# Feed-forward of blocks 1 to 3 as Strassen's seven half-size products, with weight sums made in block 0

## The edit

In block 0 the feed-forward is as before, but for each weight fill POOL now makes four sums and differences of its quarter blocks (SUMS), and SP stores these and three quarter blocks as they are to a table in HBM (`combo`). In blocks 1 to 3 the feed-forward is computed with the Winograd form of Strassen's scheme: the 2x2 blocks are halves of the output, halves of the contracted dimension and the two token tiles, so seven products of half size stand for eight. Their weights come from the table by plain bf16 DMAs on SP, 7168 bytes per partition each; the sums on the activation side (`h_sum`, `f_sum`) and the joining of the products are made by DVE and ACT, with products 1, 6, 7, 4 and 2, 5, 3 gathered in two sets of PSUM banks. `h` is half of the hidden dimension, `g` four of its eight column groups. Buffers are laid out anew over one another, weight slots go from 8 to 6, the norms move to other places in the lists, and the final scaling of a block moves behind the first stage of the next. The core of the diff:

```diff
-NSLOT = 8
+NSLOT = 6
...
+FIRST1 = (2, 1, 5, 3, 6, 7, 4)
+ORDER1 = (2, 1, 5, 6, 3, 7, 4)
+ORDER2 = (1, 6, 7, 2, 4, 5, 3)
+FILL = 3584
+DUO = 1024
+def order1(h, g):
+    return FIRST1 if h == 0 and g == 0 else ORDER1
+def duo1(h, s, p):
+    return h * 56 + (s // 2) * 14 + order1(h, s // 2).index(p) * 2 + s % 2
+def duo2(h, kk, og, p):
+    return h * 56 + 28 + ORDER2.index(p) * 4 + kk * 2 + og
...
-        out += [("wi", i, cg) for cg in (2, 3, 1, 0)]
-        out += [("tap", i, gi) for gi in range(4)]
-        out += [("wo", i, og) for og in range(2)]
-        for q in range(4):
-            out += [("w1", i, q, hg) for hg in range(2)]
-            out += [("w2", i, q, og) for og in range(2)]
+        out += [("wi", i, 2), ("wi", i, 3), ("tap", i, 0), ("tap", i, 1), ("wi", i, 1), ("wi", i, 0),
+                ("tap", i, 2), ("tap", i, 3), ("wo", i, 0), ("wo", i, 1)]
+        if i < NL:
+            for q in range(4):
+                out += [("w1", i, q, hg) for hg in range(2)]
+                out += [("w2", i, q, og) for og in range(2)]
+        else:
+            out += [("combined", i, n) for n in range(32)]
...
+DONE = ((0, 1, 4, 5, 2, 3, 6, 7), (2, 3, 6, 7, 0, 1, 4, 5))
...
+    combo = nc.dram_tensor("combo", [NL, 128, 112 * DUO], BF16, kind="Internal").ap()
...
+    SUMS = FR[:, 8192:16384].rearrange("p (a b c) -> p a b c", a=2, b=4)
+    FQ = {n: FR[:, k * 4096:(k + 1) * 4096].rearrange("p (c t) -> p c t", c=8)
+          for k, n in enumerate(("11", "21", "22", "12", "t2", "t3", "t4"))}
+    FT = {1: FQ["12"], 2: FQ["t2"], 3: FQ["t3"], 4: FQ["t4"]}
+    HT = {n: TH[:, (n - 1) * 2048:n * 2048].rearrange("p (c t) -> p c t", c=4) for n in range(1, 5)}
+    GP = TH[:, 0:4 * PH * (HALO + NM)].rearrange("p (g a m) -> p g a m", g=4, a=PH)
...
+        def first(i, h, k, p):
+            group = ("first", i, h, k, p)
+            b = k % 4 if p in (1, 6, 7, 4) else 4 + k % 4
+            if p == 1:
+                take_bank(b, ("first21", i, h, k))
+            elif p == 2:
+                take_bank(b, ("first11", i, h, k))
+            elif p == 5:
+                take_bank(b, ("first12", i, h, k))
+            elif p == 6:
+                pe.wait_ge(*at("p1", i, h, k))
+            elif p == 3:
+                pe.wait_ge(*at("p5", i, h, k))
+            elif p == 7:
+                pe.wait_ge(*at("u2", i, h, k))
+            else:
+                pe.wait_ge(*at("t22", i, h, k))
+            for c in range(4):
+                if p in (1, 2):
+                    dc = c if p == 1 else 4 + c
+                    pe.wait_ge(*at("h", "2", i, 0, dc))
+                    rhs = H[:, dc, tsl(0)]
+                elif p == 3:
+                    pe.wait_ge(*at("h", "2", i, 1, 4 + c))
+                    rhs = H[:, 4 + c, tsl(1)]
+                else:
+                    n = {5: 1, 6: 2, 7: 3, 4: 4}[p]
+                    pe.wait_ge(*at("h_sum", i, n, c))
+                    rhs = HT[n][:, c, :]
+                ins = nc.tensor.matmul(bank(b), lhsT=combined(i, duo1(h, k // 2, p), c, k % 2, group), rhs=rhs,
+                                       start=c == 0 and p in (1, 2, 5), stop=c == 3, skip_group_check=True)
+            ins.then_inc(*up("mm", group))
+        def second(i, h, q, p, kk):
+            group = ("second", i, h, q, p)
+            b = q if p in (1, 6, 7, 4) else 4 + q
+            if kk == 0:
+                if p in (1, 2, 5):
+                    take_bank(b, ("second", i, h, q, {1: 4, 2: 2, 5: 3}[p]))
+                else:
+                    pe.wait_ge(*at("x2", i, h, q, {6: 1, 7: 6, 4: 7, 3: 5}[p]))
+            for c in range(4):
+                kp = 4 * kk + c
+                if p in (1, 2, 3):
+                    name = {1: "11", 2: "21", 3: "22"}[p]
+                    pe.wait_ge(*at("f" + name, i, h, kp))
+                    rhs = FQ[name][:, kp, :]
+                else:
+                    n = {5: 1, 6: 2, 7: 3, 4: 4}[p]
+                    pe.wait_ge(*at("f_sum", i, h, n, kp))
+                    rhs = FT[n][:, kp, :]
+                ins = nc.tensor.matmul(bank(b), lhsT=combined(i, duo2(h, kk, q // 2, p), c, q % 2, group), rhs=rhs,
+                                       start=kp == 0 and p in (1, 2, 5), stop=kp == 7, skip_group_check=True)
+            if kk == 1:
+                ins.then_inc(*up("mm", group))
...
+        def combined_products(i):
             l, nb = i % NL, i // NL
             last = l == NL - 1
             more = last and nb + 1 < NB
+            norm_sum("2", i, 1, 7)
+            for h in range(2):
+                for g in range(2):
+                    for p in order1(h, g):
+                        for k in range(4 * g, 4 * g + 4):
+                            first(i, h, k, p)
+                for p in ORDER2:
+                    for kk in range(2):
+                        for q in range(4):
+                            second(i, h, q, p, kk)
+                        if h == 1 and kk == 0 and p == 5:
+                            norm_sum("f" if last else "1", nb if last else i + 1, 0, 0)
+                        if more and h == 1 and kk == 0 and p == 3:
+                            norm_sum("1", i + 1, 1, 1)
+                    if more and h == 1 and p == 7:
+                        norm_sum("1", i + 1, 0, 7)
...
+        def first_group(i, h, g):
+            quads = range(4 * g, 4 * g + 4)
+            for k in quads:
+                act.wait_ge(*at("mm", ("first", i, h, k, 1)))
+                if g or h:
+                    act.wait_ge(*at("f21", i, h if g else h - 1, k - 4 if g else k + 4))
+                step(out=S[:, k % 4, :], in_=bank(k % 4), func=AF.Identity).then_inc(*up("p1", i, h, k))
+            for k in quads:
+                act.wait_ge(*at("mm", ("first", i, h, k, 5)))
+                if g or h:
+                    act.wait_ge(*at("f22", i, h if g else h - 1, k - 4 if g else k + 4))
+                step(out=S[:, 4 + k % 4, :], in_=bank(4 + k % 4), func=AF.Identity).then_inc(*up("p5", i, h, k))
+            for k in quads:
+                act.wait_ge(*at("mm", ("first", i, h, k, 6)))
+                act.wait_ge(*at("f11", i, h, k))
+                step(out=S[:, k % 4, :], in_=bank(k % 4), func=AF.Identity).then_inc(*up("u2", i, h, k))
+            for k in quads:
+                act.wait_ge(*at("t12", i, h, k))
+                step(out=S[:, k % 4, :], in_=S[:, k % 4, :], func=AF.Relu).then_inc(*up("r12", i, h, k))
+            for k in quads:
+                act.wait_ge(*at("r12", i, h, k))
+                step(out=FQ["12"][:, k, :], in_=S[:, k % 4, :], func=AF.Square).then_inc(*up("f12", i, h, k))
+            for k in quads:
+                act.wait_ge(*at("t22", i, h, k))
+                step(out=S[:, 4 + k % 4, :], in_=S[:, 4 + k % 4, :], func=AF.Relu).then_inc(*up("r22", i, h, k))
+            for k in quads:
+                act.wait_ge(*at("mm", ("first", i, h, k, 4)))
+                act.wait_ge(*at("f12", i, h, k))
+                step(out=S[:, k % 4, :], in_=bank(k % 4), func=AF.Relu).then_inc(*up("r21", i, h, k))
+            for k in quads:
+                act.wait_ge(*at("r22", i, h, k))
+                step(out=FQ["22"][:, k, :], in_=S[:, 4 + k % 4, :], func=AF.Square).then_inc(*up("f22", i, h, k))
+        def combined_products(i):
+            last, nb = i % NL == NL - 1, i // NL
+            more = last and nb + 1 < NB
+            root("2", i, 1)
+            for h in range(2):
+                for g in range(2):
+                    first_group(i, h, g)
+            end = ("f", nb) if last else ("1", i + 1)
+            if more:
...
+        def h_sum(i, n, c):
+            out = HT[n][:, c, :]
+            if n == 1:
+                dve.wait_ge(*at("h", "2", i, 1, c))
+                a, b = H[:, c, tsl(1)], H[:, c, tsl(0)]
+            elif n == 2:
+                dve.wait_ge(*at("h", "2", i, 1, 4 + c))
+                dve.wait_ge(*at("h_sum", i, 1, c))
+                a, b = H[:, 4 + c, tsl(1)], HT[1][:, c, :]
+            elif n == 3:
+                dve.wait_ge(*at("h", "2", i, 1, 4 + c))
+                a, b = H[:, 4 + c, tsl(1)], H[:, c, tsl(1)]
+            else:
+                dve.wait_ge(*at("h_sum", i, 2, c))
+                a, b = H[:, 4 + c, tsl(0)], HT[2][:, c, :]
+            nc.vector.tensor_tensor(out=out, in0=a, in1=b, op=ALU.subtract).then_inc(*up("h_sum", i, n, c))
+        def f_sum(i, h, n, kp):
+            if n == 3:
+                dve.wait_ge(*at("f22", i, h, kp))
+                dve.wait_ge(*at("f12", i, h, kp))
+                a, b = FQ["22"], FQ["12"]
+            elif n == 1:
+                dve.wait_ge(*at("f_sum", i, h, 3, kp))
+                dve.wait_ge(*at("f11", i, h, kp))
+                a, b = FQ["12"], FQ["11"]
+            elif n == 2:
+                dve.wait_ge(*at("f_sum", i, h, 1, kp))
+                a, b = FQ["22"], FT[1]
+            else:
+                dve.wait_ge(*at("f_sum", i, h, 2, kp))
```

(211 more changed lines are left out.)

427 lines of the change are left out of this document (246 added, 181 removed).

## The computation

```python
def reference(x, norm1_g, w_in, ..., w_out, norm2_g, w_ff1, w_ff2, final_g):
    for l in range(DEPTH):
        h = rms_norm(x, norm1_g[l])
        proj = jnp.einsum('bsd,dc->bsc', h, w_in[l])
        ...
        x = x + jnp.einsum('bsc,cd->bsd', mix, w_out[l])
        h = rms_norm(x, norm2_g[l])
        f = jnp.square(jax.nn.relu(jnp.einsum('bsd,df->bsf', h, w_ff1[l])))
        x = x + jnp.einsum('bsf,fd->bsd', f, w_ff2[l])
    return rms_norm(x, final_g)
```

## Where the time went without the edit

| | |
|---|---|
| Time, median of 3 runs | 2961.78 us (2961.69 to 3061.11) |
| Profiled execution: time, span of the slowest core | 2959.37 us, 2958.3 us |
| Spans of the 8 cores | 2936.3 to 2958.3 us |
| Mean granted TensorE clock | 0.969 on both dies |
| PE busy | 2731.5 us, 92% of the span, 13156 matmuls |
| DVE busy | 1475.7 us, 50% |
| ACT busy | 894.0 us, 30% |
| POOL busy | 162.2 us, 5% |
| Chain that ended last | PE 79%, DVE 7%, DMA 6%, ACT 3%, issue 3% |
| DMA moved | 301.94 MB, mean 102 GB/s |

### Its profile

One profiled execution on the slowest core, in us unless ns is written; L12 is line 12 of the kernel. 1 busy time (PEld: TensorE's weight loads), 2 busy tenths in 40 slices (PEclk: granted clock), 3 DMA queues, 4 the chain that ended last, 5 costly groups with the idle time before them and its releaser, 6 DMA issues.

```text
span 2958.3 us, 37365 instructions; the slowest of 8 cores (2936.3 to 2958.3 us)
## 1 busy us (share of the span) xinstructions
PE 2731.5 (92%) x13156; PEld 1288.6 (44%) x13156; DVE 1475.7 (50%) x2156; ACT 894.0 (30%) x1441; POOL 162.2 (5%) x193
## 2 busy tenths in 40 slices
PE   5799997899979999899978999989998899998998
PEld 1444444344444444444435444444444444453443
DVE  3753456543745435553555534554454644555444
ACT  2431134312443113431234222252232521234113
POOL 1010000100000000000000000000000000000000
PEclk9899999999989999999999999999999999999999
DMA  8685606945468451675466653476456755238521
GB/s 141 140 123 76 86 2 145 154 72 86 145 147 127 69 83 64 119 131 86 82 185 124 97 84 58 113 115 115 73 118 180 121 79 86 65 87 135 81 34 57
DMA packets 277298, 301.94 MB, mean 102 GB/s; under 512 B 18816, under 2 KB 246272, under 8 KB 272896
## 3 DMA queue, kind: packets, MB, share of 16 engines
q0 software_dynamic: 189280, 184.56, 42.8%
q1 hardware_dynamic: 87840, 114.99, 12.9%
HBM read 442.12 MB, written 41.94 MB: 164 GB/s over the span
## 4 chain that ended last, share of the span: by engine, by line
PE 79%; DVE 7%; DMA 6%; ACT 3%; issue 3%; SPq 2%; ACTq 0%; DVEq 0%; POOL 0%; POOLq 0%
PE ps L274 79%; DVE H L710 2%; DMA GP<-spd 2%; DMA MIX<-gad 2%; DMA W<-w_in 2%; DVE F L827 1%; DVE W L740 1%; DMA spd<-MIX 1%; DVE MIX L722 1%; SPq L1011 1%; SPq L1048 1%; DVE SQ L797 1%; DMA gad<-GP 0%; ACT U L516 0%; ACT GP L589 0%
## 5 line engine op out<-in xcount | busy, mean ns | idle before, releaser
L274 PE MATMUL ps<-H,W 128*128 128x512 bf16 x5632 | 1260.6, 384 | 40.5 <-DVE H L710 35.3
L274 PE MATMUL ps<-F,W 128*128 128x512 bf16 x4096 | 893.1, 379 | 4.8 <-DVE F L827 4.8
L274 PEld LDWEIGHTS ps<-H,W 128*128 128x128 bf16 x5632 | 555.1, 99 | 726.8 <-issue 84.4
L814 DVE TENSOR_TENSOR X<-ps,X 128x512 f32<-128x512 f32 x640 | 439.9, 693 | 596.8 <-PE ps L274 596.8
L274 PEld LDWEIGHTS ps<-F,W 128*128 128x128 bf16 x4096 | 399.7, 98 | 490.7 <-issue 10.9
L597 ACT ACTIVATE SIG<-ps 128x512 f32<-128x512 f32 x256 | 152.8, 597 | 851.4 <-PE ps L274 849.4
L827 DVE TENSOR_TENSOR F<-ps,SIG 128x512 bf16<-128x512 f32 x256 | 177.3, 693 | 251.0 <-ACT SIG L597 250.6
L827 DVE TENSOR_TENSOR F<-ps,RT 128x512 bf16<-128x512 f32 x256 | 177.4, 693 | 218.2 <-ACT RT L597 218.2
L274 PE MATMUL ps<-MIX,W 128*128 128x512 bf16 x1024 | 243.3, 401 | 41.2 <-DVE SQ L797 35.3
L597 ACT ACTIVATE RT<-ps 128x512 f32<-128x512 f32 x256 | 152.9, 597 | 282.1 <-PE ps L274 267.5
L710 DVE SCALAR_TENSOR_TENSOR H<-X,PV,NSD 128x512 bf16<-128x512 f32 x208 | 194.3, 976 | 46.6 <-ACT NSD L532 46.6
(11 more groups left out here) (81 smaller groups left out, 1131.7 us busy)
## 6 DMA issues: line engine op xcount, KB each, us to landing
W<-w_ff POOLq DMA_DIRECT2D x128, 1024.0 KB, 11.4
W<-w_in POOLq DMA_DIRECT2D x30, 1024.0 KB, 8.8
W<-tapd SPq DMA_DIRECT2D x24, 1024.0 KB, 5.2
X<-xT SPq DMA_DIRECT2D x64, 256.0 KB, 7.2
W<-w_out POOLq DMA_DIRECT2D x16, 1024.0 KB, 18.0
outT<-X SPq DMA_DIRECT2D x16, 1024.0 KB, 4.7
MIX<-xT SPq DMA_DIRECT2D x48, 256.0 KB, 4.8
spd<-MIX SPq DMA_DIRECT2D x32, 256.0 KB, 7.3
```

The costliest lines, as they stand in the source:

```text
L274: return nc.tensor.matmul(out, lhsT=lhsT, rhs=rhs, start=first, stop=last)
L814: nc.vector.tensor_tensor(out=xap, in0=bank(bank_of[group]), in1=xap, op=ALU.add).then_inc(*up("x", i, name, dc, tt))
```

## Expected

The prediction took TensorE to bound the kernel in the feed-forward; 2962 us, less 166 us for matmuls that go, plus 91 us given back in four places, gave 2887 us, range 2835 to 2955.

## Timing with the edit

New time over old: 0.9584, so faster.

The changed kernel is faster: it stands to the kernel before as 0.9584 (95% interval 0.9451 to 0.9717), that is 2838 us against 2961 us. The ratio leaves out the two of its four runs in which one die had a clock of 0.90 to 0.93, so the median over all four, 2888.89 us (2821.16 to 2987.0), is no measure of the change.

The account below looks back on a forecast made before the run.

Parts of the forecast that it names:

- the main term: Six feed-forwards of blocks 1 to 3: 768 matmuls of 0.216 us go, all on the path, 166 us off.
- Sums at the head of the feed-forward: Start of each changed feed-forward: VectorE's 44 operations, about 30 us, against 24.2 us of products; 4 us each, 24 us.
- Twelve sums between the halves: After the last first-half products: sums ahead of the bank-freeing add outlast products; 1 us, twelve times, 12 us.
- From layer 0 to layer 1: Eight normalisations stand behind the last adds, 1.36 us each; TensorE waits some 10 us, three times, 30 us.
- Weight sums in block 0: Block 0: fills and table stores take 7.2 + 6.1 us of all DMA engines per 13.8 us fill; 25 us allowed.
- The way to slower, GpSimd at 4.4 us per sum: Block 0: GpSimd's four sums add 4.6 us to each of 32 fills, 147 us, 3010 us; slower by over 2%: 0.06.

## Afterwards

### Why the prediction was right in direction and too small

The forecast was 2887 us, a gain of 75 us: 166 us for matmuls that go, less 91 us given back in four places. The measured ratio, 0.9584, is a gain of about 123 us to 2838 us; on core 0, whose clock was 0.968 before and 0.969 after, the gain is 164 us. That 2838 us lies inside the stated range, which began at 2835, is luck: the main term was right, but 36 us of the 91 never came, a gain of 44 us was not in the sum, and what brought the time back up was block 0, and the mixers of layer 0, on the other cores.

**The main cause.** The gain is the 768 matmuls that are no longer issued. The forecast took 768 x 0.216 = 166 us off the path; measured, the six changed feed-forwards went from 1366.2 to 1202.0 us, 164.2 us less, and on every core by the same amount within 0.4 us. Two runs show that it is the count of matmuls. The kernel before with seven of eight feed-forward matmuls in blocks 1 to 3, and no sums at all, spent 1193.4 us in them (ratio of the whole 0.9374). The changed kernel with one product issued twice, so that it again had eight, spent 1366.9 us, and stood to the kernel before as 1.0027: all of the gain was gone. TensorE sets the pace in both forms: it waited 8.7 us in the six feed-forwards before and 8.4 after, though VectorE was busy for 122.60 us of 199.

**Sums at the head of the feed-forward, forecast 4 us each, 24 us: wrong.** VectorE was thought to be behind at the start, with 44 operations at the price of an add from PSUM, 0.69 us. But 16 of them are differences of two bf16 tiles in SBUF, which took 0.415 us each and four in a row 1.42 us; TensorE waited 0.23 and 0.25 us, less than the 0.84 us of before.

The Trainium skill, page "VectorE: DVE Perf Modes", section "The perf-mode tier table", has it that a two-tensor operation on bf16 in SBUF runs at up to twice its plain rate, and that any operand in PSUM keeps it at the plain one. The trace agrees, 0.415 against 0.69 us. It also shows that bf16 in SBUF alone is not enough: the gating product of the mixer, two such tiles read through views that step over the tokens, took 0.692 us.

**Twelve sums between the halves, forecast 1 us each time, 12 us: wrong, for the same reason.** These sums stand ahead of the add that frees a bank for the second products. They took 0.417 us each, and the 224 second products ran in one row of 48.51 us without a wait.

**From layer 0 to layer 1, forecast 10 us three times, 30 us: right in kind, a little large.** The normalisations do stand behind the last adds. TensorE's timeline there, core 0, changed kernel:

```profile
1110.75 0.38 PE L360 MATMUL ps<-H,W 128*128 128x512 bf16 x1
1111.69 0.38 PE L360 MATMUL ps<-H,W 128*128 128x512 bf16 x1 [0.56 <-DVE H L952]
1113.46 0.38 PE L360 MATMUL ps<-H,W 128*128 128x512 bf16 x1 [1.40 <-DVE H L952]
...
1119.30 0.59 PE L360 MATMUL ps<-H,W 128*128 128x512 bf16 x1 [1.19 <-DVE H L952]
1120.44 3.48 PE L360 MATMUL ps<-H,W 128*128 128x512 bf16 x9 [0.55 <-DVE H L952]
```

Each matmul waits for one normalised tile, 6.4 us in all. The stage up to the convolution grew from 35.4 to 43.9 us; besides the wait, its clock was 0.88 in place of 0.95. Over the three blocks that is 131.8 us in place of 106.0, 26 us more.

**Weight sums in block 0, forecast 25 us for DMA engines that are almost full: the wrong cause.** The DMA engines were as full as forecast (a share of 0.93 from 530 to 795 us), yet no fill came late, on any core. On core 0 the first feed-forward took 234.3 us in place of 226.8, the second 229.8 in place of 230.1, and the block as a whole 0.9 us more. On cores 1, 3 and 5 the block took 17 to 19 us more, nearly the size that was forecast, most of it in the first feed-forward (242 to 244 us). These losses have a cause I had not named, VectorE held up by the sums, told in the last section. On cores 6 and 7 a low clock came on top (0.86 from 192 to 427 us on core 7), and the block took 842 us.

**The way to slower, GpSimd at 4.4 us per sum: it did not come.** A sum took 2.13 us, four and the issue 9.4 us of a fill's 13.8 us.

**What the sum left out.** Two moves outside the products, nearly equal and opposite on core 0. The spread transfers, which lay the convolution's input out anew by way of HBM, now stand ahead of the stores and loads in SyncE's queue: the mixers of layer 0 became 44.1 us shorter. In the kernel before, moving one store and the loads of X behind the spreads, alone, took 36.7 us from the same stages and turned a wait of 16.67 us into one of 0.37 (ratio of the whole 0.9884, 0.9758 to 1.0009). But with the new layout and order and plain products the kernel took 1.0126 of the time of before, since TensorE then waited up to 23.5 us for the gathers that bring the convolution's output back; the changed kernel, whose weight loads are queued behind the gathers, keeps the 44 us. Against it, the mixers of layer 1 became 39.4 us longer, from the late normalisations and from loads of the convolution's weights that come later (waits of 3.4 to 4.1 us). So on core 0 the total came out near the bare price of the matmuls, which is a coincidence of these terms: -164.2 - 44.1 + 39.4 + 0.9 + 3.9 = -164.1 us.

**Open.** On core 0 the gain is 164 us, by the ratio 123 us. Between them lie block 0 on the other cores and, on cores 1, 3 and 5, mixers of layer 0 of 380 to 385 us in place of 366. Why the clock fell on cores 6 and 7 in block 0, and whether the weight sums had a part in it, was not tried.

### What to carry to other kernels

Where TensorE is busy 99% of a stage, work that replaces matmuls by sums on other engines is worth the full price of the matmuls, as long as the sums fit between their operands' arrival and their use; price each sum by its own kind of operand (0.417 us for two bf16 tiles in SBUF, 0.69 us with PSUM), not by the nearest row. Look for what such a rewrite moves along: the place of a store in an in-order DMA queue was worth 37 us by itself, more than a fifth of the products' gain, and late normalisations and tap loads took 39 us back (core 0). And look at more than one core: block 0 cost 0.9 us on core 0 and 17 to 19 us on three others.

### What the hardware showed that was not expected

A VectorE operation with both tensors in SBUF can stand still for several GpSimd instructions. Timeline of VectorE and GpSimd in block 0, core 0, changed kernel:

```profile
198.76 2.13 POOL L1367 TENSOR_TENSOR FR<-W 128x1024 bf16<-128x1024 bf16 x1
199.19 6.41 DVE L952 SCALAR_TENSOR_TENSOR H<-X,PV,NSD 128x512 bf16<-128x512 f32 x1
200.84 2.13 POOL L1368 TENSOR_TENSOR FR<-W 128x1024 bf16<-128x1024 bf16 x1
202.92 2.12 POOL L1370 TENSOR_TENSOR FR<-FR,W 128x1024 bf16<-128x1024 bf16 x1
205.18 2.40 POOL L1372 TENSOR_TENSOR FR<-W,FR 128x1024 bf16<-128x1024 bf16 x1
205.52 0.68 DVE L1069 TENSOR_TENSOR FR<-ps,S 128x512 bf16<-128x512 f32 x1
```

The normalisation, 0.73 us elsewhere, took 6.41 us and ended 0.56 us after the third of three sums in a row; the next operation, which reads PSUM and one SBUF tile, ran in 0.68 us beside the fourth. TensorE waited 5.0 us for H in this feed-forward, against 0.8 us before: 4.2 of the 7.5 us that it grew by. On cores 1, 3 and 5 more of the normalisations met the sums. On core 1 two of them took 7.35 and 6.64 us, TensorE stood still for 4.9 us and again for 4.5, and the feed-forward took 243.7 us.

The Trainium skill's page "SBUF — State Buffer", section "SBUF: two separate sides", says that a VectorE instruction with two SBUF inputs and a GpSimd instruction that reads SBUF share one port pair as an exclusive lock. The trace agrees, 6.41 us in place of 0.73, and shows beyond it that GpSimd's next instruction can take the pair again before VectorE gets it.
